# Probability transposes in the attention and mLSTM heads as fp32 products with the identity instead of transpose-mode instructions

## The chip, the cores and the metric

One core of one Trainium2 chip (trn2). The metric is the device time of one execution in microseconds (us), taken as the median over runs of the kernel. The profile is one execution taken by the hardware profiler; its span is counted from the first to the last instruction.

## What is computed

A two-layer diffusion-transformer block over 256 latent and 256 context tokens (512 rows, four tiles of 128), width 1024. Each layer: a modulation vector from the conditioning, a modulated RMSNorm, an input projection, a mixer with three kinds of heads, an output projection, a second norm and a feed-forward part (a dense SwiGLU in layer 0, eight experts with top-2 routing in layer 1). Only the latent rows are returned. What matters here are the heads. For the six GQA and the four MLA heads:

```python
s = jnp.einsum('bhgqd,bhkd->bhgqk', qi, k, preferred_element_type=F32) * scale
p = jax.nn.softmax(s, axis=-1)
return jnp.einsum('bhgqk,bhkd->bhgqd', p.astype(v.dtype), v)
```

and for the four mLSTM heads the weights of the same shape are products of decays and scores:

```python
w = jnp.exp(dmat - m_t[..., None]) * jnp.einsum('bhtd,bhsd->bhts', qc, kc)
num = a_inter[..., None] * jnp.einsum('bhtd,bhde->bhte', qc, c_st) + jnp.einsum('bhts,bhse->bhte', w, vc)
```

In the kernel the mLSTM, too, is done as one masked product over all keys, so both kinds of head have one scheme: scores, weights, weights transposed, weights times values.

## The kernel before, in words

The program is written by hand for each engine, with semaphores between them and eight PSUM banks whose uses are laid out by `plan_banks`. The order of the work on an engine is the order in which it is written.

The heads of a layer are cut into units (`mixer_units`). A unit is one query tile of 128 rows with one head over 512 keys (latent queries), or with two heads over 256 keys (context queries), or one mLSTM head (256 or 512 keys). Layer 0 has 46 units, layer 1, where context queries are not needed, has 28. Every unit has four blocks of 128 keys, but for the eight mLSTM units of context rows in layer 0, which have two: 38 x 4 + 8 x 2 = 168 blocks in layer 0 and 28 x 4 = 112 in layer 1, 280 in all.

A unit takes these steps:

- `scores(i)` on TensorE: queries times keys into a bank S (lines 983, 986, 988);
- VectorE takes the row maximum (L1856) and ScalarE the exponential (L1443), or for an mLSTM unit ScalarE makes decays (L1455, L1457) and VectorE multiplies (L1880 to L1897); the result is the row tile `PA` (in the memory called hT);
- `turn(i)` on TensorE: each 128x128 block of `PA` is transposed into a bank T (L998);
- ScalarE copies T to `PT` (L1463, tiles hT and mix);
- `values(i)` on TensorE: `PT` times the values, 64 or 96 columns, into a bank O (L1015), and VectorE scales it into `OROW` (L1863 to L1871, tile bigA).

The loop of `heads` on TensorE is a software pipeline: in turn i it issues `scores(i)`, then `turn(i-2)`, then `values(i-3)`:

```python
if 0 <= i - TURN_AFTER < len(units):
    turn(i - TURN_AFTER)
if 0 <= i - VALUES_AFTER:
    values(i - VALUES_AFTER)
```

Between the units stand pieces of other work on TensorE: at some of them `modulation` (L847, 32-column products on streamed weights, eight instructions that use different column groups of the array), after four of those `turn_modulation` (L858: sixteen fp32 products with only two moving columns), and `decay_rows` (L974), which spreads a row over the partitions, and whose bank ScalarE must empty before the next. `keep_warm` (L839) issues products with no use of their own before known gaps.

All fp32 operands here are plain fp32 but for the large projections, which split each number in two fp32r parts and take three products (`three`, L823 to L825). Other places use transpose mode, too, and are left as they are: `norm` (L869), `prepare` (L920, L926, L933, L951, L959), `out_project` (L1054), `experts` (L1169). Other places have plain fp32 products of 128x128 by 128 columns: `spread` (L1044: a broadcast column as the stationary operand, the identity as the moving one) and `gather` of the experts (L1134).

Of the kernel before, what the change touches and what calls it, by code (L numbers as in the profile page):

```python
# [36 lines left out]
P = 128  # L37
# [82 lines left out]
def decay_rows_for(layer, unit):  # L120

    first = unit[0] == "M" and unit[2] == memory_tiles(layer)[0]
    return unit[1][0] + 1 if first and unit[1][0] + 1 < MH else None


def mixer_units(layer):

    att = []
    for t in query_tiles(layer):
        together = [(0, 1), (4, 5), (2, 6), (3, 7), (8, 9)]  # L130
        att += [("A", hs, t) for hs in (together if t < 2 else [(h,) for h in range(AH + LH)])]
    mem = [("M", (h,), t) for h in range(MH) for t in memory_tiles(layer)]
    out, share = [], len(mem) / len(att)
    for i, u in enumerate(att):
        if math.floor(i * share) > math.floor((i - 1) * share):
            out.append(mem.pop(0))
        out.append(u)
    assert not mem
    return out


def ranks(layer):

    seen, out = {"A": 0, "M": 0}, []
    for u in mixer_units(layer):
        out.append(seen[u[0]])
        seen[u[0]] += 1
    return out
# [20 lines left out]
def modulation_steps(layer):  # L169

    units = mixer_units(layer)
    steps = [(quad, i) for quad in quads_in_heads(layer) for i in range(5)]
    return {units[(n + 1) * len(units) // (len(steps) + 1)]: step for n, step in enumerate(steps)}
# [112 lines left out]
def build(nc, a, consts, out):  # L286
# [5 lines left out]
    with ExitStack() as ctx:  # L292
# [5 lines left out]
        def sem(name):  # L298
            if name not in sems:
                sems[name] = ctx.enter_context(nc.semaphore(name))  # L300
            return sems[name]
# [32 lines left out]
        def view(t, at, *dims):  # L334
            n = int(np.prod(dims))
            v = t[:, at:at + n]
            if len(dims) == 1:
                return v
            if len(dims) == 2:
                return v.rearrange("p (a b) -> p a b", a=dims[0])  # L340
            return v.rearrange("p (a b c) -> p a b c", a=dims[0], b=dims[1])
# [16 lines left out]
        PA = view(hT, 1024, 2, 512)  # L358
# [28 lines left out]
        ident = cst[:, C_ID:C_ID + P]  # L387
# [56 lines left out]
        def evacuated(eng, name):  # L444

            b, n = plan.at[name]
            eng.wait_ge(bank_free[b], n + 1)
# [215 lines left out]
        def keys(u):  # L663

            return 256 if u[2] < 2 else TOK
# [132 lines left out]
        def _(pe):  # L798
# [28 lines left out]
            def product(name):  # L827

                b, n = plan.at[name]
                if n:  # L830
                    pe.wait_ge(bank_free[b], n)
                return bank[b], bank_full[b]

            def keep_warm(before, times):


                o, _ = product(before)
                for _ in range(times):
                    pe.matmul(o[:, :], ident, cst[:, 0:512], start=True, stop=True)  # L839

            def modulation(L, q, i):

                o, full = product(("mod", L, q, i))
                for half in range(2):
                    w = tile()
                    for k in range(4):
                        mm = pe.matmul(o[32 * k:32 * k + 32, :], cwide[:, 4 * half + k, :], w[:, k, :], start=half == 0, stop=half == 1)  # L847
                mm.then_inc(full, 1)

            def turn_modulation(L, q, rows):  # L850

                for i in range(4):
                    evacuated(pe, ("mod", L, q, i))
                o, full = product(("modT", L, q))
                for i in range(4):
                    for k in range(4):
                        at = 8 * i + 2 * k
                        mm = pe.matmul(o[:, at:at + 2], rows[:, i, k * P:(k + 1) * P], cst[:, C_QUADS:C_END], start=True, stop=True)  # L858
                mm.then_inc(full, 1)
# [102 lines left out]
            def heads(L):  # L962
                keep_warm(("C", L, 0, 0), 3)
                for g in range(4):
                    evacuated(pe, ("gqaT", L, g))
                for g in range(8):
                    evacuated(pe, ("mlaH", L, g))
                pe.wait_ge(sem(f"qk_ready{L}"), 2)
                pe.wait_ge(sem(f"select_ready{L}"), 1)

                def decay_rows(h):
                    for d in range(2):
                        o, full = product(("C", L, h, d))
                        pe.matmul(o[:, :], SELECT[0:36, h * P:(h + 1) * P], CS[0:36, d, :], start=True, stop=True).then_inc(full, 1)  # L974

                def scores(i):
                    kind, hs, t = units[i]
                    nk, rows = keys(units[i]), slice(t * P, (t + 1) * P)
                    o, full = product(("S", L, units[i]))
                    for x, h in enumerate(hs):  # L980
                        to = o[:, x * nk:(x + 1) * nk]
                        if kind == "M":
                            mm = pe.matmul(to, QK[0:MD, h, rows], QK[0:MD, 4 + h, 0:nk], start=True, stop=True)  # L983
                        elif h < AH:
                            p = slice(64 * (h // 3), 64 * (h // 3) + 64)
                            mm = pe.matmul(to, GT[p, h % 3, rows], GT[p, 3, 0:nk], start=True, stop=True)  # L986
                        else:
                            mm = pe.matmul(to, MT[0:LQK, h - AH, rows], MT[0:LQK, 4 + h - AH, 0:nk], start=True, stop=True)  # L988
                    mm.then_inc(full, 1)

                def turn(i):
                    if units[i][0] == "A":
                        evacuated(pe, ("S", L, units[i]))
                    else:
                        pe.wait_ge(sem(f"weights_ready{L}"), rank[i] + 1)
                    o, full = product(("T", L, units[i]))
                    for b in range(len(units[i][1]) * keys(units[i]) // P):
                        mm = pe.transpose(o[:, b * P:(b + 1) * P], PA[:, i % 2, b * P:(b + 1) * P], ident)  # L998
                    mm.then_inc(full, 1)

                def values(i):
                    kind, hs, t = units[i]
                    evacuated(pe, ("T", L, units[i]))
                    o, full = product(("O", L, units[i]))
                    nb = keys(units[i]) // P
                    for x, h in enumerate(hs):
                        for b in range(nb):
                            if kind == "M":
                                v, n = PMV[:, b, h * MD:(h + 1) * MD], MD
                            elif h < AH:  # L1010
                                v, n = PAVCQ[:, b, 64 * (h // 3):64 * (h // 3) + 64], 64
                            else:
                                v, n = VM[:, b, h - AH, :], 64
                            at = (x * nb + b) * P
                            mm = pe.matmul(o[:, x * n:(x + 1) * n], PT[i % 2][:, at:at + P], v, start=b == 0, stop=b == nb - 1)  # L1015
                    mm.then_inc(full, 1)

                units, rank, steps = mixer_units(L), ranks(L), modulation_steps(L)
                decay_rows(0)
                for i in range(len(units) + VALUES_AFTER):  # L1020
                    if i < len(units):
                        scores(i)
                        if decay_rows_for(L, units[i]):
                            decay_rows(decay_rows_for(L, units[i]))
# [4 lines that stand above are left out]
                    if i < len(units) and units[i] in steps:  # L1029
                        quad, k = steps[units[i]]  # L1030
                        if k < 4:
                            modulation(*quad, k)
                        else:
                            turn_modulation(*quad, MODROW["heads"])
# [194 lines left out]
            o, full = product(("cond",))  # L1229
            pe.transpose(o[:, 0:2 * KT], COND, ident[0:2 * KT, 0:2 * KT]).then_inc(full, 1)  # L1230
            pe.wait_ge(sem("bias_loaded"), 16)
            o, full = product(("bias",))
# [931 lines left out]
```

## Time and profile before

| | |
|---|---|
| runs, median of 3 | 2321.68 us (2318.31 to 2326.02) |
| the profiled execution, its own time | 2321.62 us |
| its span | 2319.4 us |
| mean granted TensorE clock | 0.964 |
| PE busy | 2209.3 us, 95% of the span |
| DVE busy, ACT busy | 1460.7 us (63%), 1211.2 us (52%) |
| chain that ended last | PE 87% |
| heads of layer 0, heads of layer 1 | about 252 to 401 us, about 1140 to 1231 us |

PE is TensorE's matmul, PEld its weight load, which runs beside it; each fp32 product is written in the records as one or more pairs of a load and a matmul. The end of a matmul record is modelled and lies in the next record, so what one costs is the distance from its start to the start of the next. The granted clock is 1.00 at TensorE's full speed (2.4 GHz) and 0.50 at the lower of its two levels (1.2 GHz).

### The profile page before, as it was taken

To read this page: it belongs to the slowest core of one execution; us is meant where nothing else is said; L and a number is where in the kernel's file an instruction comes from. 1 tells how busy PE (TensorE), PEld (TensorE's weight loads), DVE (VectorE), ACT (ScalarE), POOL (GpSimd) and SP (SyncE) were. 2 spreads that over 40 slices of the span, in tenths; PEclk is the share of its full clock that TensorE was granted. 3 is DMA by queue.
4 is the path that set the end of the run, shared out by engine and by line. 5 is a ranking of instruction groups with operands and counts; after the bars stand their busy time and mean duration, and the time that the engine had idled before them with its cause. 6 is when DMAs were issued, how large, how long until landed. Compare 5 with 4: busy or idle time off the path is not lost.

```text
span 2319.4 us, 28339 instructions
## 1 busy us (share of the span) xinstructions
PE 2209.3 (95%) x10512; PEld 1753.3 (76%) x10512; DVE 1460.7 (63%) x1636; ACT 1211.2 (52%) x1254; POOL 54.0 (2%) x105
## 2 busy tenths in 40 slices
PE   4998999989999999999898899999999999999998
PEld 2795666768888888797466787888888887878886
DVE  1436445453343333646355788888888888888887
ACT  2342444242322322433254577777777777777775
POOL 4000000000000000000000000000000000000000
PEclk9998889999999999999799899999999999999999
DMA  9224333223223222122442699999999999999994
GB/s 298 76 94 151 121 110 110 73 92 108 90 90 109 90 87 67 40 87 66 177 146 73 218 362 334 365 337 354 349 345 366 334 371 324 363 337 365 339 346 181
DMA packets 247204, 483.87 MB, mean 209 GB/s; under 512 B 8544, under 2 KB 21488, under 8 KB 247008
## 3 DMA queue, kind: packets, MB, share of 16 engines
q1 hardware_dynamic: 245056, 478.84, 58.4%
q0 software_dynamic: 1392, 1.99, 0.4%
q10 hardware_dynamic: 688, 2.15, 0.3%
q8 instruction: 40, 0.66, 0.1%
q14 instruction: 28, 0.23, 0.0%
HBM read 481.90 MB, written 1.05 MB: 208 GB/s over the span
## 4 chain that ended last, share of the span: by engine, by line
PE 87%; DVE 6%; ACT 3%; issue 2%; DMA 2%; SPq 1%; POOL 0%; DVEq 0%; ACTq 0%; POOLq 0%
PE bank L823 23%; PE bank L825 23%; PE bank L824 23%; PE bank L1015 3%; PE bank L998 2%; DMA ring<-in_mod_w 2%; PE bank L986 1%; PE bank L847 1%; PE bank L858 1%; PE bank L1141 1%; PE bank L839 1%; SPq L702 1%; PE bank L988 1%; PE bank L1169 1%; PE bank L983 1%
## 5 line engine op out<-in xcount | busy, mean ns | idle before, releaser
L595 DVE TENSOR_TENSOR W2L<-ring,W2H 128x2048 fp32r<-128x2048 f32 x126 | 288.6, 2290 | 119.8 <-ACT W2H L590 119.8
L595 DVE TENSOR_TENSOR W0L<-ring,W0H 128x2048 fp32r<-128x2048 f32 x126 | 288.7, 2291 | 112.1 <-ACT W0H L590 112.1
L595 DVE TENSOR_TENSOR W1L<-ring,W1H 128x2048 fp32r<-128x2048 f32 x126 | 288.3, 2288 | 95.3 <-ACT W1H L590 95.3
L590 ACT ACTIVATE W2H<-ring 128x2048 fp32r<-128x2048 f32 x126 | 241.7, 1918 | 160.4 <-PE bank L825 154.1
L590 ACT ACTIVATE W1H<-ring 128x2048 fp32r<-128x2048 f32 x126 | 241.7, 1918 | 121.9 <-PE bank L825 121.9
L590 ACT ACTIVATE W0H<-ring 128x2048 fp32r<-128x2048 f32 x126 | 241.7, 1918 | 52.2 <-PE bank L825 52.0
L823 PE MATMUL bank<-W1H,TH 128*128 128x512 f32 x560 | 222.4, 397 | 7.4 <-DVE TL L2068 7.4
L823 PE MATMUL bank<-W2H,TH 128*128 128x512 f32 x560 | 225.1, 402 | 0.0
L825 PE MATMUL bank<-W2H,TL 128*128 128x512 f32 x560 | 218.3, 390 | 0.0
L825 PE MATMUL bank<-W1H,TL 128*128 128x512 f32 x560 | 218.2, 390 | 0.0
L824 PE MATMUL bank<-W2L,TH 128*128 128x512 f32 x560 | 218.2, 390 | 0.0
L824 PE MATMUL bank<-W1L,TH 128*128 128x512 f32 x560 | 218.0, 389 | 0.0
L823 PE MATMUL bank<-W0H,TH 128*128 128x512 f32 x448 | 179.1, 400 | 0.8 <-DVE TL L2046 0.8
L825 PE MATMUL bank<-W0H,TL 128*128 128x512 f32 x448 | 174.9, 391 | 0.0
L824 PE MATMUL bank<-W0L,TH 128*128 128x512 f32 x448 | 174.2, 389 | 0.0
L823 PEld LDWEIGHTS bank<-W1H,TH 128*128 128x128 f32 x560 | 105.1, 188 | 32.4 <-DVE W2L L595 8.9
L824 PEld LDWEIGHTS bank<-W2L,TH 128*128 128x128 f32 x560 | 105.2, 188 | 25.1 <-issue 3.8
L823 PEld LDWEIGHTS bank<-W2H,TH 128*128 128x128 f32 x560 | 105.2, 188 | 25.1 <-issue 3.9
L824 PEld LDWEIGHTS bank<-W1L,TH 128*128 128x128 f32 x560 | 105.2, 188 | 22.7 <-issue 1.5
L825 PEld LDWEIGHTS bank<-W1H,TL 128*128 128x128 f32 x560 | 105.1, 188 | 22.1
L825 PEld LDWEIGHTS bank<-W2H,TL 128*128 128x128 f32 x560 | 105.1, 188 | 22.0
L825 PEld LDWEIGHTS bank<-W0H,TL 128*128 128x128 f32 x448 | 84.1, 188 | 18.3
(335 smaller groups left out, 3991.9 us busy)
## 6 DMA issues: line engine op xcount, KB each, us to landing
ring<-in_moe_wg SPq DMA_DIRECT2D x112, 1024.0 KB, 6.7
ring<-in_moe_wu SPq DMA_DIRECT2D x112, 1024.0 KB, 6.9
ring<-in_moe_wd SPq DMA_DIRECT2D x112, 1024.0 KB, 6.9
ring<-in_mod_w SPq DMA_DIRECT2D x48, 1024.0 KB, 7.7
ring<-in_ffn_wg SPq DMA_DIRECT2D x14, 1024.0 KB, 5.0
ring<-in_ffn_wu SPq DMA_DIRECT2D x14, 1024.0 KB, 5.0
ring<-in_ffn_wd SPq DMA_DIRECT2D x14, 1024.0 KB, 5.0
ring<-in_w_in SPq DMA_DIRECT2D x16, 768.0 KB, 4.3
```

Source lines behind the costliest of these rows:

```text
L590: act.activation(hi, raw, ACT.Copy).then_inc(split_hi, 1)
L595: dve.tensor_tensor(lo, raw, hi.bitcast(F32), ALU.subtract).then_inc(split_lo, 1)
L702: sp.dma_start(slot_ap(slot, nk, w), src).then_inc(slot_full[slot], 16)
L823: pe.matmul(o, x[0], w[0], start=start, stop=False)
L824: pe.matmul(o, x[0], w[1], start=False, stop=False)
L825: return pe.matmul(o, x[1], w[0], start=False, stop=stop)
L839: pe.matmul(o[:, :], ident, cst[:, 0:512], start=True, stop=True)
L847: mm = pe.matmul(o[32 * k:32 * k + 32, :], cwide[:, 4 * half + k, :], w[:, k, :], start=half == 0, stop=half == 1)
L858: mm = pe.matmul(o[:, at:at + 2], rows[:, i, k * P:(k + 1) * P], cst[:, C_QUADS:C_END], start=True, stop=True)
L983: mm = pe.matmul(to, QK[0:MD, h, rows], QK[0:MD, 4 + h, 0:nk], start=True, stop=True)
L998: mm = pe.transpose(o[:, b * P:(b + 1) * P], PA[:, i % 2, b * P:(b + 1) * P], ident)
L1015: mm = pe.matmul(o[:, x * n:(x + 1) * n], PT[i % 2][:, at:at + P], v, start=b == 0, stop=b == nb - 1)
```

## The change

One line of `turn` in `heads` on TensorE. The call in transpose mode becomes a plain fp32 product: the block of `PA` is the stationary operand and the identity the moving one, in one accumulation group of its own. The semaphores, the banks, the data and the place of each instruction in the order are the same on every engine.

```diff
@@ -995,7 +995,7 @@
                         pe.wait_ge(sem(f"weights_ready{L}"), rank[i] + 1)
                     o, full = product(("T", L, units[i]))
                     for b in range(len(units[i][1]) * keys(units[i]) // P):
-                        mm = pe.transpose(o[:, b * P:(b + 1) * P], PA[:, i % 2, b * P:(b + 1) * P], ident)
+                        mm = pe.matmul(o[:, b * P:(b + 1) * P], PA[:, i % 2, b * P:(b + 1) * P], ident, start=True, stop=True)
                     mm.then_inc(full, 1)
 
                 def values(i):
```

## Rows read from the trace of the kernel before

**Rows 1.** The page: busy time; shares of the chain.

```profile
PE 2209.3 (95%) x10512; PEld 1753.3 (76%) x10512; DVE 1460.7 (63%) x1636; ACT 1211.2 (52%) x1254; POOL 54.0 (2%) x105
PE 87%; DVE 6%; ACT 3%; issue 2%; DMA 2%; SPq 1%; POOL 0%; DVEq 0%; ACTq 0%; POOLq 0%
```

**Rows 2.** Window in the heads: length, busy of PE, PEld, DVE, ACT, POOL, clock, DMA.

```profile
280.00:310.00 30.00, 29.31 (x191) 18.82 (x184) 16.40 (x57) 18.02 (x49) 3.78 (x10) 1.00 0.53 188
```

**Rows 3.** Records of line 998 and of line 1044: ns min/median/max, first and last start.

```profile
L998 PEld LDWEIGHTS bank<-cst,hT x280: 138/141/231, 261.9 to 1229.3; 128*128 128x128 f32 x140
L998 PE MATMUL bank<-cst,hT x280: 270/273/474, 261.9 to 1229.4; 128*128 128x128 f32 x140
...
L1044 PEld LDWEIGHTS bank<-cst,modT x96: 185/191/333, 400.8 to 1280.9; 128*128 128x128 f32 x96
L1044 PE MATMUL bank<-cst,modT x96: 271/275/579, 400.8 to 1281.1; 128*128 128x128 f32 x96
```

**Rows 4.** Timeline of PE, layer 0: start us, us from start to modelled end.

```profile
282.19 0.60 PE L998 MATMUL bank<-cst,hT 128*128 128x128 f32 x4
282.63 0.58 PE L1015 MATMUL bank<-mix,hT 128*128 128x96 f32 x4
283.14 1.13 PE L986 MATMUL bank<-mix 64*128 64x256 f32 x4
```

**Rows 5.** Windows with the records of line 1134 alone: length, PE, PEld, clock.

```profile
1289.40:1293.20 3.80, 3.77 (x18) 3.80 (x19) 0.50 0.02 4
1293.40:1295.10 1.70, 1.70 (x15) 1.56 (x14) 0.99 0.11 33
```

**Rows 6.** Windows with the records of line 998 alone: length, PE, PEld, clock.

```profile
255.80:266.00 10.20, 2.17 (x8) 1.60 (x8) 0.50 0.00 0
266.00:317.20 51.20, 9.96 (x62) 7.29 (x62) 1.00 0.47 165
317.20:337.70 20.50, 5.04 (x18) 3.49 (x18) 0.50 0.00 1
...
385.50:395.70 10.20, 2.29 (x11) 1.77 (x9) 0.50 0.00 0
...
1143.30:1156.90 13.60, 2.23 (x8) 1.66 (x9) 0.50 0.00 0
...
1218.30:1221.80 3.50, 0.81 (x4) 0.64 (x4) 0.51 0.00 0
```

**Rows 7.** Timeline of PE at the lower clock, layer 0.

```profile
313.53 3.69 PE L858 MATMUL bank<-cst,scr 128*128 128x2 f32 x32
...
317.93 1.06 PE L998 MATMUL bank<-cst,hT 128*128 128x128 f32 x4
318.78 1.01 PE L1015 MATMUL bank<-mix,hT 128*128 128x96 f32 x4
```

**Rows 8.** Windows of PE alone: length, PE busy, clock.

```profile
255.80:266.00 10.20, 6.77 (x23) 0.50 0.00 0
...
317.20:337.70 20.50, 19.81 (x60) 0.50 0.00 1
...
1143.30:1156.90 13.60, 11.43 (x25) 0.50 0.00 0
```

**Rows 9.** The chain of waits around 246 us: start us, us, what.

```profile
246.17 3.49 PE bank L959 x32
249.67 2.58 PE bank L839 x6
```

**Rows 10.** Windows 245.7 to 249 and 252 to 255.8: columns as in rows 2 and rows 8.

```profile
245.70:249.00 3.30, 3.30 (x30) 3.00 (x29) 1.54 (x3) 1.78 (x3) 0.00 (x0) 1.00 0.00 0
...
252.00:255.80 3.80, 2.64 (x6) 1.00 0.00 0
```

**Rows 11.** Windows of PE just behind the heads of either layer: columns as in rows 8.

```profile
406.00:412.80 6.80, 5.49 (x19) 0.50 0.09 10
1238.80:1245.60 6.80, 5.53 (x17) 0.50 0.47 154
```

## The prediction

> **What bounds the kernel now.** I read the page first. PE is busy 95% of the span and is 87% of the chain that ended last, DVE and ACT stand at 63% and 52% [rows 1]. That is an average, so the next view is the stage of the change, in windows: in a stretch of the heads of layer 0 PE is busy 29.31 of 30 us, DVE and ACT 16.40 and 18.02 of them, the DMA engines about half [rows 2]. In the timeline of PE the groups follow each other with no idle time between them: four transposes, values, scores [rows 4]. So the heads are bound by TensorE's own instructions, and what a record takes from its start to the start of the next is paid in full. PE has idle time mainly at the start of a layer's heads, where it waits for the first decay rows (6.77 busy of 10.20 us, 11.43 of 13.60 [rows 8]); nothing that it waits for there comes out of a transpose.
>
> **What the change does.** It removes 280 transposes in transpose mode and adds 280 fp32 products of the same size, same operands, same place. Nothing moves, no semaphore is added, no DMA is touched. So there is one price to find.
>
> *A transpose now.* Line 998 has 280 matmul records for 280 blocks: one record each, with one load of about 141 ns [rows 3]. At full clock a group of four starts at 282.19 and the next group at 282.63: 0.44 us, 110 ns each [rows 4]. The 273 ns of the record itself is latency, four of them overlap.
>
> *A product.* The trace has the same form elsewhere. Line 1044 multiplies a 128x128 fp32 operand with the identity, 48 products in the program and 96 records: two records each, each with its own load of about 191 ns [rows 3]. Line 1134 has the same shape with other data; in 1.70 us near the full clock 15 of its records follow each other, 113 ns each, and at the lower clock 18 in 3.80 us, 211 ns each [rows 5]. So a product costs 2 x 113 = 226 ns at full clock, and 422 ns at the lower one.
>
> *The difference* is 226 - 110 = 116 ns at full clock. At the lower clock a group of four transposes takes from 317.93 to 318.78, 0.85 us or 213 ns each [rows 7], so there it is 422 - 213 = 209 ns. Of the 280 records, 8 + 18 + 11 + 8 + 4 = 49 lie in the five stretches of the heads at half clock [rows 6]. With the clock as it is: 231 x 0.116 + 49 x 0.209 = 26.8 + 10.2 = **37.0 us**, all of it on PE's own path. If all 280 ran at full clock it would be 280 x 0.116 = 32.5 us.
>
> *What hides it.* Nothing on PE. DVE and ACT get longer pauses: each unit of PE's pipeline grows by 0.46 us (four blocks), and they had a good 40% to spare [rows 2]. ACT's copy of the turned block starts later by 0.46 us, but the scores and the next transposes stand between it and the values that read it, and the latter grow by as much. No wait comes from that. At the end of a layer, where the last units have no scores between them, the longer transposes can only fill what PE waits there; I leave that out.
>
> *What the clock gives back.* The heads have five stretches at 1.2 GHz: 10.2, 20.5, 10.2, 13.6 and 3.5 us, 58.0 us in all [rows 6]. They begin after pieces in which little streams through the array: the longest one sets in behind 3.5 us of two-column products [rows 7]. Then the clock comes back while the ordinary work of the heads runs: in the 20.5 us stretch PE is busy for 19.81 us, with transposes, narrow values (64 or 96 columns) and scores, and yet it stays low all that time [rows 8]. The change makes this work denser: the values stream 64 to 96 columns under a load of 128, each added record streams 128. The low stretches should end earlier. With H for the time at half clock in the heads, and 2 us at that level worth 1 us of full speed, the sum is 32.5 + (H - 58.0)/2. Bounds: the same work stays at the low clock, with its added records, H = 58.0 + 49 x 0.209 = 68.2: +37.6 us; or each of the five is as short as the shortest seen, H = 5 x 3.5 = 17.5: +12.3 us. I take a value between: only the 20.5 us stretch, the one that stayed low with next to no idle time, comes down to the 10.2 us of two others, H = 47.7: 32.5 - 5.2 = **+27.3 us**. What starts the low stretches (two-column products, the waits for decay rows) isn't touched, so I don't let any of them vanish.
>
> *Do transposes hold the clock up?* The trace answers: line 959 issues 32 transposes in 3.49 us with nothing else beside it [rows 9], the clock is 1.00 there and still 1.00 until 255.8 [rows 10], while the 32 two-column products that took about as long were followed by the lower clock [rows 7]. Transposes do hold it. The Trainium skill, "TensorE: Matmul & The Clock Gate", section on PE-mode transpose, says otherwise: that the full clock does not engage for transpose mode, as it isn't counted as busy the same way. By that rule the heads lose their clock by transposing, and the change would give back much more of the 58.0 us than I take; it is rival 3, worked out there from rows. The rows speak against it.
>
> *Is a product dearer than two records?* The same page's glossary says of transpose mode that it is four times faster for fp32. As an estimate by that rule a product would cost 4 x 110 = 440 ns, and the change 280 x 0.330 = +92 us. Line 1044's two records at 113 ns speak against it; it is rival 4.
>
> **The sum.** 2321.62 us is the profiled execution's own time (its span is 2319.4), and it equals the median of the runs, 2321.68, within 0.1 us. 2321.7 + 27.3 = **2349.0 us**, 1.2% slower.
>
> **The rivals.**
>
> 1. *The clock pattern stays as it is* (or new low stretches come up in the longer heads). For it: the stretches begin with pieces that the change doesn't touch, and one lasted 20.5 us with PE busy for 19.81 of them [rows 8]. Then +37 to +38 us: 2359. Chance 0.22.
> 2. *The denser work brings the clock back at once after each fall*, five stretches of 3.5 us: +12.3 us, 2334. For it: one of the five was that short already. Against: three of the others took 10 us or more under much the same work, and two of those stand at the start of a layer, where PE has idle time [rows 8]. Chance 0.13.
> 3. *Not slower*: transposes drag the clock down, and ordinary products in their place keep it up. The place is the low stretches in the heads and, close behind each layer's heads, one more of 6.8 us [rows 11]. All gone, that is 58.0/2 = 29.0 us, with the two behind 35.8 us, against 32.5 us that is added: +3.5 to -3.3 us, 2325 to 2318. The point from which it decides is 65 us at half clock that vanish. Against: rows 9 and 10, and that the falls come behind two-column products. Chance 0.05, of which 0.02 for more than 7 us faster, since that needs a cheaper product, too.
> 4. *The product costs four records' time*: +92 us, 2414. Against: rows 3 and 5, the same shape in the same kernel. Chance 0.03.
> 5. *The change does nothing*, because the toolchain turns a product with the identity into the same instruction as before: 2322. Against: line 1044 is a product with the identity and has two records each. Chance 0.02.
>
> **The numbers.** The forecast has 0.55. Its own spread is a few us on either side, by where in the work a low stretch happens to begin; the runs of the kernel before differ by 4 us up or down. The range must hold the forecast and rival 1 and the upper part of rival 2: 2335 to 2361 us. About 0.3% (7 us) is what a measurement can tell from no change. Slower by more than that are the forecast and rivals 1, 2 and 4: 0.55 + 0.22 + 0.13 + 0.03 = 0.93. Within it: rival 5 and most of rival 3, 0.05. Faster: 0.02.
>
> **What the profile of the changed kernel would show.** Line 998: 560 matmul records and 560 loads, the loads near 190 ns in place of 141; all other counts the same, PE at 10792. From the start of a group of four blocks to the next group 0.90 us in place of 0.44 at full clock. The heads of layer 0 longer by about 14 to 19 us, those of layer 1 by about 13, and the stretches outside the heads the same within 1 or 2 us. DVE's and ACT's busy times unchanged. Five low stretches or so in the heads, with 45 to 50 us in total; 65 or more would mean rival 1, under 25 rival 2, none rival 3. The forecast is wrong if the group of four takes other than 0.9 us (the price), if PE shows idle time in the middle of the heads (something else has become the bound), or if time appears outside the heads.

## The result and the profile after

| | runs, median (range) | against before |
|---|---|---|
| before | 2320.78 us (2318.31 to 2326.02, 4 runs) | |
| changed | 2351.37 us (2346.69 to 2359.45, 4 runs) | 1.0135, 95% interval 1.0104 to 1.0166 |
| changed, measured again | 2351.5 us (2350.26 to 2355.16, 4 runs; before 2319.79, 11 runs) | 1.0141, 1.0123 to 1.016 |

The change makes the kernel 30.6 us slower (31.7 in the second measurement); 2349.0 was forecast. All 280 transposes are products now, two records and two loads each. These are the records of line 998 in the changed kernel, to be held beside those of line 998 and line 1044 in [rows 3]:

```profile
L998 PEld LDWEIGHTS bank<-cst,hT x560: 186/192/337, 258.7 to 1262.4; 128*128 128x128 f32 x187
L998 PE MATMUL bank<-cst,hT x560: 273/277/581, 258.7 to 1262.5; 128*128 128x128 f32 x187
```

The page of its profile, beside [rows 1]; the third row is the granted clock in 40 slices:

```profile
PE 2246.6 (95%) x10792; PEld 1793.0 (76%) x10792; DVE 1461.7 (62%) x1636; ACT 1212.3 (52%) x1254; POOL 53.8 (2%) x105
...
PEclk9997888889999999989698899999999999999999
...
PE 87%; DVE 5%; ACT 2%; issue 2%; DMA 2%; SPq 1%; POOL 0%; DVEq 0%; ACTq 0%; POOLq 0%
```

DVE and ACT do the same work in the same time (within 1.1 us each); nothing but PE has changed. This profiled execution took 2355.49 us, in the upper half of the range, and its clock has something that no other profile of this case has: where it was at its upper level it was granted at 0.95, not 1.00, until 1510 us. In windows of PE alone (length, busy, clock, DMA) in the heads of layer 0:

```profile
262.00:320.00 58.00, 57.31 (x391) 0.94 0.41 146
```

For that reason I profiled the changed kernel once more, and read the times from that second profile (2351.77 us, span 2349.6). Its timeline of PE over the stretch of [rows 4]:

```profile
281.97 1.05 PE L998 MATMUL bank<-cst,hT 128*128 128x128 f32 x8
282.86 0.58 PE L1015 MATMUL bank<-mix,hT 128*128 128x96 f32 x4
283.38 1.13 PE L986 MATMUL bank<-mix 64*128 64x256 f32 x4
```

A group of four blocks takes 282.86 - 281.97 = 0.89 us, 0.90 was forecast and 0.44 is what the transposes took. By stages (from the first row spread, L974, of a layer's heads to the start of the last values, L1015), in us:

| | before | second profile | first profile |
|---|---|---|---|
| up to the heads of layer 0 | 252.2 | 249.2 (-3.0) | 249.7 (-2.5) |
| heads of layer 0 | 148.6 | 161.1 (+12.6) | 164.2 (+15.6) |
| between the heads | 739.2 | 743.2 (+3.9) | 743.3 (+4.1) |
| heads of layer 1 | 91.2 | 107.7 (+16.5) | 107.2 (+16.0) |
| after them | 1088.2 | 1088.4 (+0.2) | 1089.0 (+0.8) |
| at half clock in the heads, layer 0 + layer 1 | 41.0 + 17.1 | 27.3 + 23.9 | 27.3 + 20.5 |

The windows over the two stages, the kernel before first (length, PE, PEld, DVE, ACT, POOL, clock, DMA):

```profile
252.10:400.80 148.70, 142.15 (x817) 97.91 (x817) 73.89 (x252) 75.18 (x187) 15.06 (x40) 0.86 0.33 114
1139.90:1231.30 91.40, 87.00 (x497) 56.86 (x497) 45.50 (x140) 48.60 (x105) 7.53 (x20) 0.91 0.27 93
```

and the changed kernel, second profile:

```profile
249.10:410.40 161.30, 155.07 (x985) 115.68 (x985) 74.44 (x252) 75.87 (x187) 15.03 (x40) 0.92 0.30 105
1153.40:1261.30 107.90, 103.50 (x610) 75.00 (x609) 45.69 (x140) 49.11 (x105) 7.51 (x20) 0.89 0.22 79
```

PE has 168 records more in the first stage and about 112 more in the second, one for each block. The clock column is read so: a stage of 148.7 us at a mean of 0.86 was at half clock for about 2 x 0.14 x 148.7 = 42 us; the exact 41.0 is the sum of its low stretches. In layer 0 the clock rose from 0.86 to 0.92, so it gave something back; in layer 1 it fell from 0.91 to 0.89.

**Two terms.** All the experiments are read with one sum, that of the prediction: time added in the heads = bare price + (H - H of before)/2, where H is the time at half clock in the heads, 58.1 us in the kernel before. For the second profile: 12.6 + 16.5 = 29.05 us, H = 51.2, so the bare price is 29.05 + (58.1 - 51.2)/2 = **32.5 us, 116 ns per block**, the figure that came out of the rows of before. How far the sum can be trusted is seen where the heads got no record more (e3, e4, e6, e9): it leaves -0.1 to 1.9 us there.

### The profile page after: what moved, and what is told of

The parts are those of the page before. It is cut to its first block, busy times and chain, and to the rows that moved or that the text cites. A ratio compares the mean times of both kernels' runs of the same rounds, so it can differ in the third digit from the quotient of the medians.

```text
span 2353.3 us, 28899 instructions
## 1 busy us (share of the span) xinstructions
PE 2246.6 (95%) x10792; PEld 1793.0 (76%) x10792; DVE 1461.7 (62%) x1636; ACT 1212.3 (52%) x1254; POOL 53.8 (2%) x105
## 3 DMA queue, kind: packets, MB, share of 16 engines
HBM read 481.90 MB, written 1.05 MB: 205 GB/s over the span
## 4 chain that ended last, share of the span: by engine, by line
PE 87%; DVE 5%; ACT 2%; issue 2%; DMA 2%; SPq 1%; POOL 0%; DVEq 0%; ACTq 0%; POOLq 0%
PE bank L823 23%; PE bank L825 23%; PE bank L824 23%; PE bank L998 3%; PE bank L1015 3%; DMA ring<-in_mod_w 2%; PE bank L858 1%; PE bank L986 1%; PE bank L847 1%; PE bank L1141 1%; PE bank L839 1%; SPq L702 1%; PE bank L1169 1%; PE bank L988 1%; PE bank L983 1%
## 5 line engine op out<-in xcount | busy, mean ns | idle before, releaser
L823 PEld LDWEIGHTS bank<-W2H,TH 128*128 128x128 f32 x560 | 105.2, 188 | 25.1 <-issue 3.9
L998 PEld LDWEIGHTS bank<-cst,hT 128*128 128x128 f32 x560 | 78.2, 207 | 40.0 <-issue 33.9
```

Source lines behind the costliest of these rows:

```text
L823: pe.matmul(o, x[0], w[0], start=start, stop=False)
L998: mm = pe.matmul(o[:, b * P:(b + 1) * P], PA[:, i % 2, b * P:(b + 1) * P], ident, start=True, stop=True)
```

## The experiments

Each was timed in five rounds against the kernel before on the same chip; e0 to e3 ran on one chip, e4 to e7 on a second, e8 to e10 on a third. Every profile is that of one execution. In the table "heads" is the time added in the two stages of heads in the profile, H the half clock in them, "bare" the heads less half the change of H.

| | median, us | ratio, 95% interval | heads | H | bare |
|---|---|---|---|---|---|
| e0 changed, again | 2351.5 | 1.0141 (1.0123 to 1.016) | +29.05 | 51.2 | 32.5 |
| e1 each transpose twice | 2349.41 | 1.0132 (1.0115 to 1.0149) | +29.3 | 58.0 | 29.4 |
| e2 products in layer 1 only | 2336.91 | 1.0071 (1.0055 to 1.0088) | +16.5 | 64.9 | 13.1 |
| e3 products in the experts | 2342.08 | 1.0093 (1.0078 to 1.0109) | -0.1 | 58.1 | -0.1 |
| e4 two-column products spread | 2320.51 | 1.0007 (0.9994 to 1.002) | -2.8 | 51.2 | 0.7 |
| e5 e4 with products | 2354.69 | 1.0155 (1.0139 to 1.0171) | +35.9 | 64.9 | 32.5 |
| e6 fp32r products | 2344.22 | 1.0111 (1.0096 to 1.0127) | +30.5 | 118.3 | 0.4 |
| e7 each product twice | 2407.02 | 1.0375 (1.0361 to 1.0388) | +87.95 | 41.0 | 96.5 |
| e8 each fp32r product twice | 2393.22 | 1.0321 (1.0307 to 1.0336) | +84.9 | 171.2 | 28.4 |
| e9 128 columns for two | 2302.66 | 0.9934 (0.9921 to 0.9948) | -6.6 | 41.0 | 1.9 |
| e10 e9 with products | 2330.99 | 1.0056 (1.0042 to 1.0069) | +20.5 | 30.8 | 34.1 |

**e0, the changed kernel again.** No edit.

> The changed kernel a second time, because in its first profile the granted clock stood at 0.95 instead of 1.00 for most of the first 1510 us. My theory (products cost 116 ns more at full clock, 209 ns more at half clock, and the denser work shortens the low stretches): +24 to +30 us against the kernel before; with the clock at 1.00 the two stages of heads together are longer by 22 to 30 us, 45 to 55 us of them at half clock, and everything outside them is the same within 2 us. Rival (the 0.95 level belongs to the change): the level shows again, and the time is +32 us or more.

Measured: +31.7 us, the heads +29.05, 51.2 us at half clock, and 1.00 at the upper level throughout. So the 0.95 level doesn't belong to the change. By the sum it cost the first profile some 4 us: its heads are 31.6 us longer with H = 47.8, which leaves 36.8 against 32.5. My "same within 2 us outside" held for the sum (+1.1) and not for its parts (-3.0, +3.9), which the clock explains for the greater part: between the heads there are 54.5 us at half clock against 44.3.

**e1, each transpose twice.** What a second record costs when transpose mode stays.

```diff
-                        mm = pe.transpose(o[:, b * P:(b + 1) * P], PA[:, i % 2, b * P:(b + 1) * P], ident)
+                        for _ in range(2):
+                            mm = pe.transpose(o[:, b * P:(b + 1) * P], PA[:, i % 2, b * P:(b + 1) * P], ident)
```

> Transpose mode kept, each of the 280 transposes issued twice into the same place. My theory (a product is two records that stream as a transpose does, and transposes hold the clock up just as products do): 280 x 0.110 us at full clock with some at half clock, +24 to +31 us, within 4 us of the changed kernel, and 40 to 58 us at half clock in the heads. Rival (transposes do not count as work for the clock, so products give back clock and more transposes do not): more than 58 us at half clock in the heads, +36 us or more.

Measured: +29.6 us, 2 us under the changed kernel, H = 58.0. Its windows over the heads:

```profile
248.50:412.60 164.10, 157.95 (x985) 115.33 (x985) 74.47 (x252) 75.91 (x187) 15.08 (x40) 0.89 0.29 103
1152.40:1257.70 105.30, 100.90 (x610) 71.26 (x609) 45.68 (x140) 48.88 (x105) 7.54 (x20) 0.90 0.23 81
```

A product costs nearly what two transposes cost (bare price 29.4 against 32.5 us). Twice as many transposes leave the clock where it was (58.0 against 58.1 us): they neither starve it, as rival 3 needs, nor make it much better.

**e2, products in layer 1 only.**

```diff
-                        mm = pe.transpose(o[:, b * P:(b + 1) * P], PA[:, i % 2, b * P:(b + 1) * P], ident)
+                        if L == 1:
+                            mm = pe.matmul(o[:, b * P:(b + 1) * P], PA[:, i % 2, b * P:(b + 1) * P], ident, start=True, stop=True)
+                        else:
+                            mm = pe.transpose(o[:, b * P:(b + 1) * P], PA[:, i % 2, b * P:(b + 1) * P], ident)
```

> Products in the heads of layer 1 only (112 blocks), transpose mode in layer 0 (168 blocks). My theory: 112 x 0.116 = 13.0 us at full clock, and +-3 us by the clock: +10 to +16 us in all, all of it in the heads of layer 1. Rival (a cost that is paid once, such as a change of the clock level for the whole program or of code loading): time appears outside the heads of layer 1, or the sum is far from two fifths of the changed kernel's 27 to 31 us.

Measured: +17.1 us, a little above the range. The place is right: the heads of layer 0 take 148.6 us as before, those of layer 1 are 16.5 us longer. The bare price is 13.1 us for 112 blocks, 117 ns each; the other 3.4 us are clock: layer 1 has 23.9 us at half clock in place of 17.1. It is the same rise of low time as in e0. It is no rule for products in that layer, though: between e9 and e10, where the products come in too, layer 1 goes from 23.9 down to 13.7 us.

**e3, products in the experts.** The same change at line 1169, in `turn` of `experts`; the heads as before.

```diff
-                            mm = pe.transpose(o[:, k * P:(k + 1) * P], H[:, k * P:(k + 1) * P], ident)
+                            mm = pe.matmul(o[:, k * P:(k + 1) * P], H[:, k * P:(k + 1) * P], ident, start=True, stop=True)
```

> The heads as before; instead the 224 transposes of the experts' hidden rows (line 1169) become fp32 products. There the clock is at 1.00 nearly throughout and PE is busy 99%, so this is the price by itself: my theory 224 x 0.116 = +26.0 us (24 to 28). Rival (the weight transfers, at 80% or so of the DMA engines, or the splits on VectorE and ScalarE bind there and hide it): under 13 us.

Measured: +22.3 us, under the 24 to 28 I had given. Timeline of PE in the kernel before around one group:

```profile
1492.76 0.60 PE L1169 MATMUL bank<-cst,scr 128*128 128x128 f32 x4
1493.11 0.47 PE L823 MATMUL bank<-W0H,TH 128*128 128x512 f32 x1
```

and in e3:

```profile
1495.68 1.05 PE L1169 MATMUL bank<-cst,scr 128*128 128x128 f32 x8
1496.49 0.47 PE L823 MATMUL bank<-W0H,TH 128*128 128x512 f32 x1
```

A group takes 0.81 us in place of 0.35, and 56 groups x 0.455 = 25.5 us, where 26.0 was forecast. What I had not looked for is a wait that PE has already, once per expert, for VectorE. Of the waits of PE from 1304 us on (total, times, longest), the kernel before has

```profile
PE bank L823 <- DVE TL L2068: 7.4, 8, 0.9
```

and e3 has

```profile
PE bank L823 <- DVE TL L2068: 3.7, 8, 0.5
```

Each of the eight waits shrinks by 0.46 us, the price of one group that stands ahead of it. 25.5 - 3.7 = 21.8 us; the stage from the first L1134 to the end is 21.9 us longer.

**e4, the two-column products spread.** In the heads, `turn_modulation` gives out its sixteen products (L858) by four: after the values of its unit, and after the scores, the transposes and the values of the next. VectorE reads the result one unit later.

```diff
+            def turn_quarter(L, q, rows, i):
...
+                for k in range(4):
+                    at = 8 * i + 2 * k
+                    mm = pe.matmul(o[:, at:at + 2], rows[:, i, k * P:(k + 1) * P], cst[:, C_QUADS:C_END], start=True, stop=True)
...
                         scores(i)
+                        quarter()
...
                         turn(i - TURN_AFTER)
+                        quarter()
```

> Transposes as before; the sixteen two-column products that turn a modulation row in the heads no longer stand in one block of 3.5 us but in four groups of four between scores, transposes and values of the next unit (three such blocks in the two layers; nothing is added or left out). Theory (a stretch in which little streams through the array starts each of these three low stretches): the low stretches behind the three blocks, 20.5 + 10.2 + 3.4 = 34 us at half clock, do not come, half of that is saved: -10 to -17 us. Rival (the falls come at fixed times or from something else): the same sum of half clock in the heads and the time within 4 us of before.

Measured: nothing (1.0007, interval 0.9994 to 1.002). The low stretches of layer 0 come as before, 20.5 and 10.2 us; in layer 1 the 3.4 us are gone and the first stretch is 10.2 us in place of 13.6. The theory missed. Taken by itself this says that the two-column products don't start the low stretches. But the timeline shows how little the edit spread them; it is PE in e4 ahead of the first of the low stretches, at 311.3 us, and into it:

```profile
307.86 1.00 PE L869 MATMUL bank<-cst,scr 128*128 128x2 f32 x8
308.73 0.68 PE L995 MATMUL bank<-mix 96*128 96x256 f32 x2
309.24 0.95 PE L869 MATMUL bank<-cst,scr 128*128 128x2 f32 x8
310.05 0.63 PE L1010 MATMUL bank<-cst,hT 128*128 128x128 f32 x4
310.52 0.99 PE L869 MATMUL bank<-cst,scr 128*128 128x2 f32 x8
...
312.32 1.76 PE L869 MATMUL bank<-cst,scr 128*128 128x2 f32 x8
314.01 2.07 PE L998 MATMUL bank<-mix 64*128 64x512 f32 x2
```

The 32 records run from 307.86 to 314.01, 6.2 us in place of 3.5, and 24 of them lie in the 3.5 us ahead of the fall. e9 puts the question better.

**e5, e4 with products.** The edits of e4 and of the change together.

> The changed kernel (products in place of transposes) with the same spreading. Theory: with no fall left but the ones at the start of a layer's heads, the clock cannot give back what it no longer takes, so the difference of this kernel to the spread one with transposes is the bare price, 280 x 0.116 = 32.5 us or a little less; against the kernel before +15 to +22 us.

Measured: +35.5 us; 34.2 us above e4. The heads are 35.9 us longer with H = 64.9, bare 32.5 us again. The clock was not kept up here, so the total is well above my range; the bare price is the forecast one. With the same two-column products, e5 has 13.7 us more at half clock than e4, and the stretch behind the first block lasts 23.9 us against 20.5: here the products did not shorten it.

**e6, fp32r products.** The weights are written as fp32r by ScalarE and VectorE (the last bits of the probabilities are rounded off), and the product takes them and an identity of that type. The line of the product, against the changed kernel:

```diff
-                        mm = pe.matmul(o[:, b * P:(b + 1) * P], PA[:, i % 2, b * P:(b + 1) * P], ident, start=True, stop=True)
+                        mm = pe.matmul(o[:, b * P:(b + 1) * P], PAR[:, i % 2, b * P:(b + 1) * P], IDR[:, :], start=True, stop=True)
```

> The changed kernel with the weights written as fp32r (their last bits rounded off, the computation is less exact there) and the products in fp32r with an identity of that type: one record each instead of two. Theory (the price of the change is the second record, the stage has no other): fp32r products of few columns follow each other at 111 ns in the projections, as transposes do at 110, so all is as before, within 4 us. Rival (an ordinary product is dearer than a transpose for another reason, such as its PSUM write or its load): it stays 10 us or more above the kernel before.

Measured: +25.1 us, and the heads +30.5. My theory misses in the number. The rival has the number right (10 us or more above), but not its reason, that the record itself is dearer; the profile shows what took the time. There is one record per block (PEld, then PE, at this kernel's line 1000):

```profile
L1000 PEld LDWEIGHTS bank<-IDR,PAR x280: 186/192/338, 258.3 to 1252.5; 128*128 128x128 f32 x140
L1000 PE MATMUL bank<-IDR,PAR x280: 272/316/1095, 258.3 to 1252.6; 128*128 128x128 f32 x140
```

and at full clock it costs what a transpose costs. Timeline of e6, scores, turn, values:

```profile
302.64 1.12 PE L988 MATMUL bank<-mix 64*128 64x512 f32 x2
303.69 0.66 PE L1000 MATMUL bank<-IDR,PAR 128*128 128x128 f32 x4
304.19 0.60 PE L1017 MATMUL bank<-mix 128*128 128x64 f32 x4
```

Timeline of the kernel before, the same three steps:

```profile
300.27 1.12 PE L986 MATMUL bank<-mix 64*128 64x512 f32 x2
301.32 0.66 PE L998 MATMUL bank<-cst,hT 128*128 128x128 f32 x4
301.82 0.56 PE L1015 MATMUL bank<-mix 128*128 128x64 f32 x4
```

Both take 1.05 and 0.50 us. What differs is the clock, in the windows of e6 over the heads:

```profile
248.60:411.50 162.90, 156.75 (x817) 109.86 (x817) 73.83 (x252) 75.96 (x189) 15.03 (x40) 0.79 0.30 104
1148.50:1256.10 107.60, 103.20 (x497) 70.02 (x496) 45.61 (x140) 49.80 (x107) 7.52 (x20) 0.77 0.22 79
```

118.3 us at half clock against 58.1: half of the difference is 30.1 us, all that the heads lost. The price of the records is nil, as my theory had it; I had left out that the other term can move by itself. Records at the same pace and in the same places hold the clock less well as fp32r products than as transposes (118.3 against 58.1 us at half clock).

**e7, each product twice.** The loop of e1 around the product.

> The changed kernel with every product issued twice into the same place: four records per block. Theory (PE binds all along and VectorE and ScalarE stay under cover): 280 x 0.226 = 63 us more than the changed kernel, +90 to +97 us against the kernel before; this is also what a product would have cost by my fourth rival. Rival (something else begins to share the time, or the clock gives much back): less than +80 us.

Measured: +87.9 us, 55.5 us above e0. The heads are 87.95 us longer, H is 41.0, so the bare price is 96.5 us, 345 ns per block: three records of 115 ns on top of the one that was there. Against e0 it is 96.5 - 32.5 = 64.0 us, where 63 was forecast. PE still sets the time at 4 x 0.345 = 1.38 us more per unit of four blocks, and the clock gave back 8.6 us. The range was missed by 2 us, by the clock.

**e8, each fp32r product twice.** e6 with the loop of e1: as many records as the changed kernel, half as much streamed in each (a record of 512 columns takes 2.58/6 = 0.43 us in plain fp32 [rows 9] and 0.23 us in fp32r, as the last rows of this document show).

> The fp32r kernel with each product issued twice into the same place: two records per block, as many as the changed kernel has, but each streams its 128 columns once where a record of a plain fp32 product streams them twice (weights rounded to fp32r as there). The single fp32r product cost nothing in the groups at full clock and lost about 30 us by 118 us at half clock in the heads. Theory (how much streams through the array decides the clock, the records decide the price): +31 us for the records on top of that, and the half clock stays at 110 us or more: +52 us or more against the kernel before. Rival (more records in the same time keep the clock, whatever they stream): half clock falls to about 50 us as in the changed kernel, and the time is +30 to +35 us.

Measured: +74.7 us, H = 171.2. Windows over its heads:

```profile
248.30:433.50 185.20, 179.24 (x985) 133.27 (x984) 74.11 (x252) 76.70 (x189) 15.08 (x40) 0.79 0.26 92
1173.00:1312.70 139.70, 135.30 (x609) 96.17 (x608) 45.64 (x140) 50.35 (x107) 7.53 (x20) 0.67 0.17 61
```

e0 and e8 have the same number of records and loads in the same places and a bare price of 32.5 and 28.4 us; their heads differ by 55.9 us (the medians, on two chips, by 41.7), since one spends 51 and the other 171 us at half clock. So the number of records doesn't keep the clock. That it is the amount streamed fits with this and with e9; that the type itself, fp32r, makes the difference is not excluded by e6 and e8.

**e9, 128 columns for two.** The products of L858 move 128 columns of constants, of which the first two are the ones wanted. The rest falls on columns that a later product writes or nobody reads.

```diff
-C_TRI, C_ONE, C_IOTA, C_QUADS, C_END = 1792, 1920, 2048, 2304, 2306
+C_TRI, C_ONE, C_QUADS, C_IOTA, C_END = 1792, 1920, 2048, 2050, 2306
...
-                        mm = pe.matmul(o[:, at:at + 2], rows[:, i, k * P:(k + 1) * P], cst[:, C_QUADS:C_END], start=True, stop=True)
+                        mm = pe.matmul(o[:, at:at + P], rows[:, i, k * P:(k + 1) * P], cst[:, C_QUADS:C_QUADS + P], start=True, stop=True)
```

> The kernel before (transposes in transpose mode) with the products that turn a modulation row, at all six places, moving 128 columns instead of two; the further 126 are other constants and their results are overwritten or not read. Their records already follow each other at 109 ns for two columns, so 128 cost next to nothing at full clock. Theory (the low stretches in the heads begin behind these blocks because nothing streams in them): the falls behind the three blocks in the heads do not come, 20.5 + 10.2 + 3.4 = 34 us of half clock less, -10 to -18 us. Rival (the spread kernel did not lose the low stretches of layer 0, so something else starts them): within 4 us of before.

Measured: -15.9 us, faster than the kernel before with the interval well clear of 1. Timeline of PE in e9 at the block that precedes the 20.5 us stretch in the kernel before [rows 7]:

```profile
304.95 3.79 PE L858 MATMUL bank<-cst,scr 128*128 128x128 f32 x32
308.57 0.60 PE L983 MATMUL bank<-mix 96*128 96x256 f32 x2
309.01 0.60 PE L998 MATMUL bank<-cst,hT 128*128 128x128 f32 x4
309.45 0.58 PE L1015 MATMUL bank<-mix,hT 128*128 128x96 f32 x4
```

The block takes 3.62 us in place of 3.54, and the transposes behind it run at 0.44 per four where they took 0.85. The low stretch has not come there; a short one of 6.8 us comes later, at 316, behind the spreading of a row (L974). The falls behind the other two blocks in the heads are gone as well, and so they are in e10. Layer 0 has 17.1 us at half clock in place of 41.0. Layer 1 has more, 23.9 in place of 17.1, with one of 10.2 us early on (1145) that was not there before; why it comes is not shown. So the time fell into the range of the theory, but half clock in the heads went down by 17 us and not by 34, and the heads gave 6.6 us. The profile of e9 is 18.9 us shorter than that of before: 9.0 us of this lie ahead of the heads, where the same block stands in `prepare`, and 3.8 between the heads. Not all of the 9.0 are the edit's: with nothing changed ahead of the heads, e4 got to them 5.4 us sooner than the kernel before. Windows of PE in the kernel before:

```profile
218.20:242.10 23.90, 20.58 (x79) 0.50 0.92 342
```

and in e9, where the low stretch there is 10.2 us long (17 to 24 us in every profile of a kernel with two moving columns, and 10.2 in e10):

```profile
217.00:227.00 10.00, 7.37 (x32) 0.50 1.05 387
227.00:243.00 16.00, 16.00 (x88) 0.99 0.60 222
```

**e10, e9 with products.**

> The changed kernel with the same 128 moving columns. Theory: both kernels lose the falls, so the clock has nothing left to give back to the products and the difference between this kernel and the wide one with transposes is the bare price, 280 blocks x 0.113 to 0.116 us = 32 us (28 to 34). Rival (products lose more or less clock by themselves): the difference lies outside that.

Measured: +12.5 us to the kernel before, 28.3 us above e9 by the medians and 27.1 in the heads of the profiles; with H = 30.8 against 41.0 the bare price between the two is 27.1 + 5.1 = 32.2 us, 115 ns per block.

## Why the prediction came out as it did

- **PE binds the heads, and the price is paid in full.** Right, as far as the sum of the two terms can tell (2 us). DVE's and ACT's work is unchanged, and even with 1.38 us more per unit (e7) the bare price stays at 115 ns a record.
- **One record of 110 ns becomes two of 113 at full clock, +116 ns per block, 32.5 us.** Right, and the firmest part: 32.5 us (e0), 117 ns per block (e2), 32.5 us (e5), 115 ns (e10 against e9), and a group of four in 0.89 us. In the experts the group costs the same, but 3.7 of 25.5 us fall into a wait that PE had anyway (e3). That kind of wait I had looked for in the heads only, where there is next to none.
- **The clock gives back 5.2 us.** Near in the sum, but by luck. H was put at 47.7 and came out as 47.8 and 51.2, giving back 5.2 and 3.5 us. The reason for it, that denser work ends the low stretches sooner, isn't borne out. Where products replace transposes, H falls by 6.9 us in e0 and by 10.2 from e9 to e10, but it rises by 6.8 in e2 and by 13.7 from e4 to e5. In e5, with the same bare price, the heads are 35.9 us longer and not 29.05, which is near rival 1 (+37). The way to the 5.2 us was wrong, too. I had one stretch, the 20.5 us one, come down to 10.2 us and no other change. In fact layer 0 lost 13.7 us of low time in more than one place (in e0 two stretches of 6.8 us in place of the one of 20.5, and 3.4 in place of the last 10.2), and layer 1 gained 3.4 to 6.8 us by low stretches that were not there before. So the parts of the forecast were off: "the heads of layer 0 longer by about 14 to 19 us, those of layer 1 by about 13" against +12.6 and +16.5 in e0 (+15.6 and +16.0 in the first profile, with the lower granted clock). In e0 two new ones begin at 1184 and 1208, each behind a row spread; timeline of PE at the second:

```profile
1206.30 0.49 PE L974 MATMUL bank<-CS,SELECT 36*128 36x512 f32 x1
1207.47 0.49 PE L974 MATMUL bank<-CS,SELECT 36*128 36x512 f32 x1 [0.69 <-ACT spare L1434]
1207.90 2.02 PE L998 MATMUL bank<-cst,hT 128*128 128x128 f32 x8
```

  The same piece stands in the kernel before and no fall comes behind it there (the clock is 1.00 from 1160 to 1170 and from 1183 to 1190). Falls behind it in layer 1 are in e0, e2, e5 and e7, not in e10; the reason isn't shown. It is what rival 1 names in passing, new low stretches in longer heads.
- **"The stretches outside the heads the same within 1 or 2 us."** Missed in the parts, -3.0 and +3.9, and held in the sum. Half clock went from 34.1 to 27.3 us ahead of the heads and from 44.4 to 54.6 between them; half of each, -3.4 and +5.1, is about what was measured.
- **Transposes hold the clock.** The row argument (32 transposes in 3.49 us, clock at 1.00 [rows 9, 10]) is borne out by e1: with twice the transposes H is 58.0 against 58.1. e6 says more: with fp32r products in the place of the transposes, at the same pace, H is 118.3. By the Trainium skill, "TensorE: Matmul & The Clock Gate", PE-mode transpose, the full clock doesn't engage for transpose mode; the measurements differ here, and they decide. The glossary of that page of the Trainium skill has transpose mode four times faster for fp32; the runs show a factor of two: a product is two records of 113 ns where a transpose is one of 110, and four records per block (e7) cost +87.9 us where the change costs +31. So rival 4 is out.
- **What starts the low stretches.** Two-column products start three of the five: with 128 columns in the same places and almost the same time no fall comes behind the three blocks (e9, e10). The two at the start of a layer's heads stay (10.2 and 13.6 us), and others come behind row spreads (at 316 us in e9, at 1208 in e0). e4 alone would have misled.
- **The total.** 2349.0 against 2351.4 and 2351.5. The second profile is 30.2 us longer than that of before: the 27.3 us of the forecast, 1.7 us for the H that came out at 51.2 and not 47.7, and 1.1 us outside the heads. The 32.5 us in the 27.3 are shown; that the clock took off about as much as forecast is not more than chance.

## What to carry to other kernels

On an engine that is bound by its own instructions count the records, and take what one costs from the distance between starts, at each clock level; a use of the same form elsewhere in the kernel is a good price tag (the record count of line 1044 and the pace of line 1134 gave 32.5 us, to within what could be measured). Then keep a second term for the clock: a change that costs no time by its records can lose 30 us (e6), and one that adds useless columns where the records keep nearly the same pace can win 16 us (e9). Forecast that term as a spread of both signs, and not as one value: here its change with the products lay between -10 and +14 us of half clock. In these heads the transposes of fp32 data are better in transpose mode; where a kernel has a row of products with few columns, try them wider.

## What was not expected of the hardware

- In one profile of the changed kernel, and in no other, the granted clock stood at 0.95 wherever it would be 1.00, from 58 to 1510 us. Long fp32 products felt it: two scores of 512 columns (L986) took 1.08 us from start to next start, against 1.05. The fp32r products of the projections and the feed-forward part did not. Timeline of PE in that profile:

```profile
313.90 1.15 PE L986 MATMUL bank<-mix 64*128 64x512 f32 x2
314.98 1.17 PE L998 MATMUL bank<-cst,hT 128*128 128x128 f32 x8
...
440.00 0.39 PE L824 MATMUL bank<-WAL,HH 128*128 128x512 f32 x1
440.22 0.39 PE L825 MATMUL bank<-WAH,HL 128*128 128x512 f32 x1
440.45 0.39 PE L823 MATMUL bank<-WAH,HH 128*128 128x512 f32 x1
```

  and in the second profile, at 1.00, with the same 0.23 us from one to the next:

```profile
439.93 0.39 PE L824 MATMUL bank<-WAL,HH 128*128 128x512 f32 x1
440.15 0.39 PE L825 MATMUL bank<-WAH,HL 128*128 128x512 f32 x1
440.38 0.39 PE L823 MATMUL bank<-WAH,HH 128*128 128x512 f32 x1
```

- An fp32r product of 128 columns costs the same 110 to 125 ns as a transpose or a record of an fp32 product, though records of 512 columns show the difference (0.23 us in fp32r, 0.43 in fp32). Each has a load of 128 columns ahead of it; that this load sets the pace is likely, but no run here varies it alone.
- Seven kernels that do the same useful work in the heads spend 31, 41, 51, 58, 65, 65 and 118 us there at half clock (e10, e9, e0, e1, e2, e5, e6). How busy PE looks doesn't tell them apart, it is 95 to 96% in all of them. Wider two-column products lower it and fp32r products raise it; the products of this change move it either way.
